# The way into a mixture of experts and the join at its end, in a two-layer step of a hybrid model

### What does this kernel compute?

```python
def moe_ffn(h, w_router, wg, wu, wd):
    B, T, D = h.shape
    x = h.reshape(B * T, D)
    logits = (x @ w_router).astype(jnp.float32)
    vals, idx = lax.top_k(logits, TOP_K)
    w = jax.nn.softmax(vals, axis=-1)
    combine = jnp.sum(jax.nn.one_hot(idx, N_EXPERTS, dtype=jnp.float32) * w[..., None], axis=1).astype(h.dtype)
    out = jnp.zeros_like(x)
    for e in range(N_EXPERTS):
        out = out + combine[:, e:e + 1] * swiglu(x, wg[e], wu[e], wd[e])
    return out.reshape(B, T, D)

# in layer 1, for the context and the latent tokens alike
h = modulate(rmsnorm(y, ffn_norm[l]), sh2, sc2)
y = y + g2 * moe_ffn(h, w_router[0], w_exp_gate[0], w_exp_up[0], w_exp_down[0])
```

### Which lines change?

The router's weights are loaded and split at the start of the kernel, with tiles of their own. The part of the weight ring that has its own tile (`rawx`) moves to where the normed activations don't lie, so its first loads wait for the residual of the last mixer (`x1_made`) instead of the first pick. The logits are made per tile and token-major (24 matmuls of 8 columns for a tile, the first tile's ahead of the third tile's transposes) instead of expert-major for all tokens and then transposed. Routing does what the pick needs first and the softmax weights, the list of extra items and three of the four first splits behind it; the barrier of all engines is gone, and the matmuls on the identity that fill TensorE's waits are placed anew. At the end ScalarE and VectorE weight and add the gathered rows in place behind the last split; TensorE adds the sum by identity matmuls to the banks to which the last expert's part is spread, whose rows are weighted as they leave PSUM; VectorE multiplies by the gate and adds to `x`. Pool has no part in it.

```diff
-                        if not more and n in JOIN_AT:
-                            t = JOIN_AT.index(n)
-                            act.wait_ge(pair_loaded[t], 32)
-                            if t == 2:
-                                act.wait_ge(joined, 1)
-                            s.activation(pair[t % 2], rows_of[0][:, t, :], ACT.Copy, scale=moe["r"][:, 5, t, 0:1]).then_inc(pair_scaled, 1)
                         if not more and n == EU - 1:
                             act.wait_ge(pickT_psum, 1)
                             s.activation(moe["pickT"][:], psum[5][:, 0:TOK].rearrange("p (t i) -> p t i", t=NT),
                                          ACT.Copy).then_inc(pickT_made, 1)
-                    act.wait_ge(unit_used, EU * (r + 1))
+                            s.activation(moe["wrow"][:], psum[5][:, TOK:TOK + 8], ACT.Copy).then_inc(pickT_made, 1)
+                            for t in range(NT):
+                                act.wait_ge(pair_loaded[t], 32)
+                                s.activation(rows_of[0][:, t, :], rows_of[0][:, t, :], ACT.Copy,
+                                             scale=moe["r"][:, 5, t, 0:1]).then_inc(pair_scaled, 1)
                     if more:
+                        act.wait_ge(unit_used, EU * (r + 1))
                         act.wait_ge(o_stored, 16 * (r + 1))
                         s.activation(ostage[:, 512:D], psum[7][:], ACT.Copy).then_inc(o_made, 1)
                     else:
+                        act.wait_ge(pickT_made, 2)
                         for b in range(2):
-                            s.activation(moe["oh"][:, 512 * b:512 * (b + 1)], psum[6 + b][:], ACT.Copy).then_inc(oh_made, 1)
+                            if b == 0:
+                                act.wait_ge(down_half, r + 1)
+                            else:
+                                act.wait_ge(unit_used, EU * (r + 1))
+                            s.activation(moe["oh"][:, 512 * b:512 * (b + 1)], psum[6 + b][:], ACT.Copy,
+                                         scale=moe["wrow"][:, LAST_Q:LAST_Q + 1]).then_inc(oh_made, 1)
...
-            def dve_moe(dve, v, link, barrier):
+            def dve_moe(dve, v, link):
                 R = moe["r"]
-                dve.wait_ge(wr_hi, 1)
-                v.tensor_tensor(moe["wrl"][:], moe["wr"][:], moe["wrh"][:].bitcast(f32), ALU.subtract).then_inc(wr_made, 1)
-                for n in range(2):
-                    expert_lo(dve, v, 0, n)
+                expert_lo(dve, v, 0, 0)
                 for t in range(NT):
                     v.tensor_scalar(moe["token"][:, t, :], cst("kexp")[:, 1:2].to_broadcast([P, 2]), float(P * t), None, ALU.add)
 
                 dve.wait_ge(lg_psum, 1)
-                link(v.tensor_copy(R[:, 0], psum[2][:, 0:NT * 8].rearrange("p (t e) -> p t e", t=NT)))
+                link(v.tensor_copy(R[:, 0], psum[6][:, 0:NT * 8].rearrange("p (t e) -> p t e", t=NT)))
                 for t in range(NT):
                     last = v.max(R[:, 2, t, :], R[:, 0, t, :])
                 link(last)
                 for t in range(NT):
                     last = v.max_index(moe["ix"][:, t, :], R[:, 2, t, :], R[:, 0, t, :])
                 link(last)
-                v.tensor_tensor(R[:, 1, :, 0:1], R[:, 2, :, 1:2], R[:, 2, :, 0:1], ALU.subtract).then_inc(route_made, 1)
                 link(v.tensor_copy(R[:, 3], moe["ix"][:]))
-                io = cst("iota")[:, 0:8]
-                for t in range(NT):
-                    for c2 in range(2):
-                        last = v.tensor_scalar(R[:, 6 + c2, t, :], io, R[:, 3, t, c2:c2 + 1], None, ALU.is_equal)
+                io = cst("iota")[:, 0:8].unsqueeze(1).to_broadcast([P, NT, 8])
+                for c2 in range(2):
+                    last = v.tensor_tensor(R[:, 6 + c2], io, R[:, 3, :, c2:c2 + 1].to_broadcast([P, NT, 8]), ALU.is_equal)
                 link(last)
                 v.tensor_tensor(R[:, 10], R[:, 6], R[:, 7], ALU.add).then_inc(route_made, 1)
-
-                dve.wait_ge(lg_exp, 1)
-                link(v.tensor_scalar(R[:, 4, :, 0:1], R[:, 1, :, 0:1], 1.0, None, ALU.add))
-                link(v.reciprocal(R[:, 5, :, 0:1], R[:, 4, :, 0:1]))
-                link(v.tensor_tensor(R[:, 5, :, 1:2], R[:, 5, :, 0:1], R[:, 1, :, 0:1], ALU.mult))
-                for t in range(NT):
-                    for c2 in range(2):
-                        last = v.tensor_scalar(R[:, 8 + c2, t, :], R[:, 6 + c2, t, :], R[:, 5, t, c2:c2 + 1], None, ALU.mult)
-                link(last)
-                v.tensor_tensor(moe["cmb"][:], R[:, 8], R[:, 9], ALU.add)
-                expert_lo(dve, v, 0, 2)
-                expert_lo(dve, v, 0, 3)
+                v.tensor_tensor(R[:, 1, :, 0:1], R[:, 2, :, 1:2], R[:, 2, :, 0:1], ALU.subtract).then_inc(route_made, 1)
 
                 dve.wait_ge(rank_psum, 1)
                 link(v.tensor_scalar(R[:, 11], psum[1][:, 0:NT * 8].rearrange("p (t e) -> p t e", t=NT), 1.0, None, ALU.add))
                 link(v.tensor_tensor(R[:, 11], R[:, 11], R[:, 10], ALU.mult))
-                for cc in range(1 + CHUNKS_OVER):
-                    last = v.tensor_scalar(moe["posc"][:, :, 8 * cc:8 * cc + 8], R[:, 11], -1.0 - P * cc, None, ALU.add)
-                link(last)
-                barrier(pool_too=True)
+                link(v.tensor_scalar(moe["posc"][:, :, 0:8], R[:, 11], -1.0, None, ALU.add))
...
-                        if q is None and n in JOIN_AT:
-                            t = JOIN_AT.index(n)
-                            dve.wait_ge(pair_scaled, t + 1)
-                            dve.wait_ge(pair_loaded[t], 32)
-                            v.scalar_tensor_tensor(out=pair[t % 2], in0=rows_of[1][:, t, :], scalar=R[:, 5, t, 1:2], in1=pair[t % 2],
-                                                   op0=ALU.mult, op1=ALU.add).then_inc(pair_added, 1)
+                        if q is None and n == EU - 1:
+                            for t in range(NT):
+                                dve.wait_ge(pair_scaled, t + 1)
+                                dve.wait_ge(pair_loaded[t], 32)
+                                v.scalar_tensor_tensor(out=rows_of[1][:, t, :], in0=rows_of[1][:, t, :], scalar=R[:, 5, t, 1:2],
+                                                       in1=rows_of[0][:, t, :], op0=ALU.mult, op1=ALU.add).then_inc(pair_added, 1)
                     dve.wait_ge(down_half, r + 1)
                     if q is not None:
                         dve.wait_ge(o_stored, 16 * (r + 1))
...
                         for b in range(2):
                             dve.wait_ge(oh_made, b + 1)
                             cs = slice(512 * b, 512 * (b + 1))
-                            v.tensor_tensor(moe["ol"][:, cs], psum[6 + b][:], moe["oh"][:, cs].bitcast(f32),
-                                            ALU.subtract).then_inc(ol_made, 1)
+                            v.scalar_tensor_tensor(out=moe["ol"][:, cs], in0=psum[6 + b][:], scalar=moe["wrow"][:, LAST_Q:LAST_Q + 1],
+                                                   in1=moe["oh"][:, cs].bitcast(f32), op0=ALU.mult, op1=ALU.subtract).then_inc(ol_made, 1)
...
                 pick(0, 0)
-
+                list_ids(0)
                 for cc in range(1, 1 + CHUNKS_OVER):
-                    last = v.tensor_scalar(moe["over"][0:1, 8 * (cc - 1):8 * cc], psum[1][0:1, NT * 8:NT * 8 + 8],
+                    v.tensor_scalar(moe["posc"][:, :, 8 * cc:8 * cc + 8], R[:, 11], -1.0 - P * cc, None, ALU.add)
+                dve.wait_ge(rank_psum, 2)
+                for cc in range(1, 1 + CHUNKS_OVER):
+                    last = v.tensor_scalar(moe["over"][0:1, 8 * (cc - 1):8 * cc], psum[2][0:1, 0:8],
                                            float(P * cc), None, ALU.is_gt)
                 link(last)
                 link(v.tensor_tensor(moe["over"][:], moe["over"][:], cst("number")[0:1, :], ALU.mult))
                 link(v.max(moe["sorted"][:], moe["over"][:]))
                 v.tensor_copy(moe["extra"][:], moe["sorted"][:]).then_inc(extra_listed, 1)
-                list_ids(0)
+                for n in range(1, AHEAD):
+                    expert_lo(dve, v, 0, n)
+
+                dve.wait_ge(lg_exp, 1)
+                link(v.tensor_scalar(R[:, 4, :, 0:1], R[:, 1, :, 0:1], 1.0, None, ALU.add))
+                link(v.reciprocal(R[:, 5, :, 0:1], R[:, 4, :, 0:1]))
+                link(v.tensor_tensor(R[:, 5, :, 1:2], R[:, 5, :, 0:1], R[:, 1, :, 0:1], ALU.mult))
+                for c2 in range(2):
+                    last = v.tensor_tensor(R[:, 8 + c2], R[:, 6 + c2], R[:, 5, :, c2:c2 + 1].to_broadcast([P, NT, 8]), ALU.mult)
+                link(last)
+                v.tensor_tensor(moe["cmb"][:], R[:, 8], R[:, 9], ALU.add)
 
                 turn(0)
...
-                    dve.wait_ge(joined, t + 1)
                     part = sbflat[:, 512 * i:512 * (i + 1)]
```

(124 more changed lines are left out.)

### What did one profiled run look like?

The page is one execution under the profiler, slowest core; times in us unless marked ns, Lnnn a source line. Parts: engine busy times, 40 slices in busy tenths (PEclk is TensorE's granted clock), DMA queues, the critical chain, the costliest instruction groups (busy, mean ns, idle before and its releaser), DMA issues.

```text
span 1361.3 us, 18149 instructions
## 1 busy us (share of the span) xinstructions
PE 1261.9 (93%) x6625; PEld 1048.7 (77%) x6626; DVE 842.5 (62%) x943; ACT 638.3 (47%) x797; POOL 223.9 (16%) x310
## 2 busy tenths in 40 slices
PE   5899988998999999989998998599999999999994
PEld 3676765778999999979777576488888888887872
DVE  0633465664243343383536655579889989988988
ACT  1432334432232232334423441268778778776771
POOL 1211932111000000022383111100000000000044
PEclk9999999999999999989999998899999999999997
DMA  9666664659535244135445553588999999999991
GB/s 347 207 237 218 246 192 149 206 180 350 207 107 171 92 135 142 66 104 206 155 155 186 186 159 105 190 315 341 362 412 354 357 385 384 356 376 374 347 377 46
DMA packets 95194, 322.72 MB, mean 237 GB/s; under 512 B 7024, under 2 KB 35920, under 8 KB 84384
## 3 DMA queue, kind: packets, MB, share of 16 engines
q1 hardware_dynamic: 83328, 280.73, 55.7%
q0 software_dynamic: 11808, 41.21, 9.3%
HBM read 303.00 MB, written 18.91 MB: 236 GB/s over the span
## 4 chain that ended last, share of the span: by engine, by line
PE 79%; DVE 9%; DMA 6%; issue 4%; ACT 2%; POOL 1%; SPq 0%; DVEq 0%; ACTq 0%; POOLq 0%
PE bank L1737 16%; PE bank L1739 15%; PE bank L1738 15%; PE bank L705 6%; PE bank L688 4%; PE bank L690 4%; PE bank L689 4%; PE bank L1755 3%; DVE wlo L408 2%; DMA raw<-in_w_ada 2%; PE bank L1911 2%; PE bank L1922 2%; DMA raw<-in_w_in 2%; DVE wlo L1407 1%; PE bank L810 1%
## 5 line engine op out<-in xcount | busy, mean ns | idle before, releaser
L408 DVE TENSOR_TENSOR wlo<-rawx,whi 128x1408 fp32r<-128x1408 f32 (+2 forms) x126 | 181.9, 1481 | 19.7 <-ACT whi L403 19.7
L408 DVE TENSOR_TENSOR wlo<-raw,whi 128x1408 fp32r<-128x1408 f32 (+1 forms) x126 | 175.4, 1430 | 19.6 <-ACT whi L403 19.4
L403 ACT ACTIVATE whi<-raw 128x1408 fp32r<-128x1408 f32 (+1 forms) x126 | 149.8, 1212 | 48.1 <-PE bank L1739 46.6
L1737 PE MATMUL bank<-whi,xeh 128*128 128x512 f32 (+1 forms) x432 | 163.3, 378 | 2.4 <-DVE wlo L408 2.4
L1739 PE MATMUL bank<-whi,xel 128*128 128x512 f32 (+1 forms) x432 | 162.4, 376 | 0.0
L1738 PE MATMUL bank<-wlo,xeh 128*128 128x512 f32 (+1 forms) x432 | 162.2, 376 | 0.0
L403 ACT ACTIVATE whi<-rawx 128x1408 fp32r<-128x1408 f32 (+2 forms) x126 | 146.9, 1212 | 30.5 <-PE bank L1739 30.5
L1407 DVE TENSOR_TENSOR wlo<-raw,whi 128x2048 fp32r<-128x2048 f32 (+3 forms) x42 | 86.9, 2073 | 112.8 <-ACT whi L1191 112.7
L1191 ACT ACTIVATE whi<-raw 128x2048 fp32r<-128x2048 f32 (+3 forms) x42 | 72.3, 1722 | 141.9 <-DMA raw<-in_w_in 102.7
L1737 PE MATMUL bank<-whi,hTh 128*128 128x512 f32 (+2 forms) x336 | 125.8, 374 | 5.3 <-DVE wlo L1407 3.4
L1739 PE MATMUL bank<-whi,hTl 128*128 128x512 f32 (+2 forms) x336 | 123.5, 368 | 0.0
(11 more groups left out here) (317 smaller groups left out, 2397.2 us busy)
## 6 DMA issues: line engine op xcount, KB each, us to landing
raw<-in_w_ada SPq DMA_DIRECT2D x48, 1024.0 KB, 6.6
raw<-in_w_exp_gate SPq DMA_DIRECT2D x36, 704.0 KB, 6.7
raw<-in_w_exp_up SPq DMA_DIRECT2D x36, 704.0 KB, 6.8
rawx<-in_w_exp_gate SPq DMA_DIRECT2D x36, 704.0 KB, 6.5
rawx<-in_w_exp_up SPq DMA_DIRECT2D x36, 704.0 KB, 7.0
raw<-in_w_exp_down SPq DMA_DIRECT2D x18, 1024.0 KB, 8.5
rawx<-in_w_exp_down SPq DMA_DIRECT2D x18, 1024.0 KB, 7.6
raw<-in_w_in SPq DMA_DIRECT2D x16, 1024.0 KB, 5.3
```

The source lines that it names most:

```text
L403: s.activation(expert_split(wflat[0], n), expert_raw(n), ACT.Copy).then_inc(unit_hi, 1)
L408: v.tensor_tensor(expert_split(wflat[1], n), expert_raw(n), expert_split(wflat[0], n).bitcast(f32), ALU.subtract).then_inc(unit_lo, 1)
L1737: mm(out, ah, bh, start=first, stop=False)
```

### How fast was the old version?

| | |
|---|---|
| time, median of 3 runs | 1365.14 us (1362.86 to 1365.16) |
| profiled execution: its own time, span of the trace | 1363.0 us, 1361.3 us |
| TensorE (PE) busy | 1261.9 us, 93% |
| VectorE (DVE) busy | 842.5 us, 62% |
| ScalarE (ACT) busy | 638.3 us, 47% |
| GpSimd (POOL) busy | 223.9 us, 16% |
| mean of the granted TensorE clock | 0.979 |
| last matmul of the output projection begins | 844.34 us |
| first matmul of the first expert begins | 888.84 us |
| last matmul of the last expert's down projection begins | 1347.04 us |

### Faster or slower?

Run time stayed within half a per cent, down by 0.3%.

| | before | after |
|---|---|---|
| time, median of 20 runs each | 1364.2 us | 1359.6 us |
| ratio, 95% interval | | 0.997 (0.9958 to 0.9982) |
| profiled execution: its own time, span | 1363.0, 1361.3 us | 1359.58, 1357.9 us |
| mean granted TensorE clock | 0.979 | 0.973 |
| way in: start of the last output-projection matmul to start of the first expert matmul | 44.3 us (844.57 to 888.84) | 51.9 us (845.06 to 896.99) |

The kernel is 4.6 us faster where 20 were forecast. The end gained 14.0 us; the way in, which was to gain 9.5, lost 7.7. The way in is counted from the matmul at 844.57 us: the one at 844.34, which the table of the kernel before names as the last of the output projection, is the last but one.

What follows compares the result with a forecast made beforehand. The prediction took TensorE to pace the experts, with the change carried by the stretches before and after them. Its terms were 9.5 + 12 - 1 = 20.5 us less, about 1345 us, range 1339 to 1352.

Steps and rivals of the forecast that it cites:

- the way in, which was to gain 9.5: From the last output projection into the first expert: earlier ids and a shorter gather, about 10 us together, counted as 9.5.
- The experts follow TensorE, so a shift of their start carries through: Expert phase: TensorE paces it, busy 9 tenths or more, so an earlier start should shorten the whole kernel.
- The logits come 1.5 us earlier: Routing: router weights load long before, but the third tile's norm and 24 short matmuls a tile leave perhaps 1.5 us.
- The list of ids comes 5.5 us earlier: Routing: VectorE picks first, without barrier and four small comparisons; ids at about 869 instead of 874.6, 5.5 us.
- The gather takes 5 us instead of 9.3: Token-row gather before the experts: 5 us expected instead of 9.3, since most of eight weight loads now run in the norm.
- The end gains 12 us and gives back about 1: Behind the last expert's down projection: 12 us less without Pool; six identity matmuls and the join give back about 1.
- The way to the other side: Loads in the norm delay normed-row stores and gather, and the late join stands whole: about 1369 us; slower 0.03.
- the late join standing whole at the end: Kernel end: the join with its identity matmuls stands whole; together with delayed stores and gather, about 1369 us; slower 0.03.

### Why was the prediction wrong in the way in and right at the end?

The kernel became 4.6 us faster instead of 20. The main cause: the new way into the experts is 7.7 us longer than the old one, not 9.5 shorter (51.9 us from the last output-projection matmul to the first expert matmul, 44.3 before), for two reasons that were taken away one by one. TensorE ran the routing at half clock (granted clock 0.50, before the change 1.00): with the logits by expert again, and with the identity matmuls that stood there before, the clock was 1.00, the way in 41.7 us and the time 1347.56 us. And three weight splits on VectorE stood beside Pool's issue of the gather, which took 5.56 us instead of 1.07: with the splits ahead of the logits it took 1.07 us again, the way in was 44.6 us and the time 1350.65 us. With both edits it was 36.9 us and the time 1346.14 us, near the 1345 us that had been forecast for the change itself. That the totals agree is in part luck: the way in gained 7.3 us there, not 9.5, and the end 14.0, not 11.

Point by point:

- *The experts follow TensorE, so a shift of their start carries through.* Right. The stretch from the first expert matmul to the last item's down projection took 428.4 us before and 430.2 to 431.1 us in all kernels with the new end, with starts between 881 and 897 us. Some 0.6 us of the growth are six recorded small matmuls that weight the last expert's rows; the rest isn't explained.
- *The logits come 1.5 us earlier.* Wrong; they came 5.0 us later (25.6 us after the last output-projection matmul, 20.6 before). This is the step that failed first. The load of the router weights, 7.2 us in the chain before, did leave the path. But 72 matmuls of 8 columns took the place of 24 of 384 columns and of 14 identity matmuls (as TensorE executes them 28), and they ran at 1.2 GHz: 0.21 us from one to the next, where the same matmuls took 0.11 us in the stretches at 2.4 GHz of two other kernels. At 0.11 us the 48 of them behind the third tile's transposes would take some 5.3 us (estimate), as long as the wide matmuls and their transposes (5.3 us, in the kernel with the logits by expert again); at half clock they took 10.2. The prediction had no term for the clock. Before the change the clock had fallen too (0.79 and 0.78 in 849 to 857 us), and was back behind 12 executed identity matmuls ahead of the third tile's transposes; 16 more stood behind these. In the changed kernel it had fallen at the same place, ahead of the first small matmul, and it stayed at 0.50 through those and the matmuls behind them, until 880.2 us. That fall itself did not decide it: with the splits moved ahead of the logits the clock was at 1.00 when the small matmuls began, fell 1 us into them and stayed down as well. With the logits by expert and the identity matmuls both put back the logits came at 18.9 us, 1.7 earlier than before the change, which is what the prediction had. The Trainium skill, TensorE: Matmul & The Clock Gate, section What's actually happening, says that the clock is gated to half or passed whole by how busy the array has been; the two levels agree with the 0.50 and 1.00 here, but how busy the record shows TensorE doesn't tell which is granted: it was recorded busy without a gap at 0.50.
- *The list of ids comes 5.5 us earlier, as VectorE picks first and the barrier is gone.* Wrong in sign: 5.1 us later (35.2 us after the last output-projection matmul, 30.1 before). The order on VectorE did what was claimed; with the clock at 1.00 the ids came at 24.2 us, 5.8 us earlier than before the change. But at half clock 18 executed identity matmuls took 4.2 us instead of 2.3 and held back the matmuls of the positions, which took 2.6 us instead of 1.5.
- *The gather takes 5 us instead of 9.3, as most loads have moved.* Wrong: 12.2 us. The prediction counted VectorE's three splits as work behind the gather, not as work against it. Pool's issue took 5.56 us instead of 1.07: it began at 881.26, 0.07 us behind the first split, and ended at 886.82, 0.95 us after the last split (885.87), so nearly its whole normal length lay behind them. The splits also released three loads beside the gather; loads don't explain the issue, which took 1.07 us beside eight of them before the change, when VectorE stood still. With the splits ahead of the logits, and so those loads too, the issue took 1.07 us and the gather 4.4 us in all, where 5 had been forecast. The Trainium skill, SBUF — State Buffer, section Who interferes with whom, says that a VectorE instruction with two SBUF inputs contends with a GpSimd instruction that reads SBUF; the split has two such inputs, the gather reads its ids there, and the trace agrees, 5.56 against 1.07 us; which of Pool's accesses was held up isn't shown.
- *The end gains 12 us and gives back about 1.* Right, a little too small: 14.0 us (44.0 to 30.0), the same with the old way in, where the whole kernel took 1351.47 us. The down rows of the last item fell from 29.8 to 15.3 us between their first and last matmul. The two groups of three splits took 8.7 us less without Pool's multiplies and adds beside them (6.45 instead of 15.17), and the joins of VectorE between the splits, 5.9 us, went behind the last one; no run took these two apart. Behind the rows the new join costs 0.4 us (14.3 to 14.7 us to the end of the span).
- *The way to the other side: the loads in the norm delay the stores of the normed rows.* It didn't happen on the path. Pool's wait for its stores ended at 866.50, the ids came at 880.22; with both edits 866.40 and 869.99. The other half of this step, the late join standing whole at the end, is the 0.4 us of the step above.

What stays open: which property of the 72 matmuls, their 8 columns, their number or their weight loads, kept the clock low or let it fall. With their form kept and the identity matmuls put back the clock fell twice behind them and the way in was 47.3 us; the wide form without those identity matmuls was not run. Each clock is that of one profiled execution of a kernel: at the second tile's transposes it had fallen before and after the change, and not in the other five kernels.

### What carries over to other kernels?

A matmul that only fills a wait can be part of the critical path through the clock. Where a change puts other matmuls in its place, read the granted clock of the stretch, and price each new matmul at both levels until the trace says which one it gets. Before work is moved into a wait, look at what the other engines start in it: three splits on VectorE that filled a wait cost 4.5 us, because they stood beside the one instruction of Pool that all waited for.

### What did the runs show of the hardware?

- TensorE stayed at half clock for 10.2 us in which it was recorded busy throughout, with 8-column matmuls (0.50 in 860.20 to 870.40 us), and in two other kernels the clock fell from 1.00 to 0.50 in the middle of a row of them (0.11 us from one to the next, then 0.21).
- Pool's issue of an indirect DMA of 128 rows took 1.06 to 1.07 us in four kernels with no split of VectorE beside it, in two of them beside eight weight loads, and 5.56, 5.56 and 5.57 us in three kernels beside three splits; the splits themselves weren't slowed (4.68 us for three, 1.62 us one alone).
- A gather of 128 rows of 4 KB landed 4.4 and 4.5 us after its start with no load beside it, 9.3 us beside eight weight loads.
